# Rotary lanes on VectorE, expert weights in 8 KB runs, gather and scatter in rounded halves

## The chip, the cores and the metric

The kernel runs on one core of a Trainium2 chip. The metric is the device time of the program in microseconds (us), the median of several runs; less is better. Engines are named TensorE (products, PE in the profile, PEld its weight loads), VectorE (DVE), ScalarE (ACT), GpSimd (POOL) and SyncE (SP, which issues the transfers).

## The reference

512 tokens of width 1024 go through two blocks. The first block ends with an expert layer: 16 experts, each picks 64 tokens by a router's softmax, gathers them, computes `silu(x @ w_gate) * (x @ w_up) @ w_down`, scales by the gate and adds the rows back. The second block has two layers, each with three kinds of attention, a gated merge and a feed-forward part. Two of the attentions turn some lanes of queries and keys by position (rotary).

```python
aff = softmax(logits, axis=1); gate, idx = top_k(aff, 64)      # per expert
xg  = xn[idx]
y   = (silu(xg @ w_gate) * (xg @ w_up)) @ w_down * gate
out = zeros((n, d)).at[idx].add(y)
# rope: first `half` lanes x1, next `half` lanes x2
rot = concat([x1*cos - x2*sin, x2*cos + x1*sin])
```

All inputs and the output are float32.

## The kernel before

All data lies with features on the 128 partitions and tokens along the row. Each engine has a program of its own; they meet on semaphores. PSUM has eight banks of 128x512, handed out round robin in the order of the keys given to `Ring.begin`; a product's bank must be `vacant` (read by its last reader) before it is written and `filled` before it is read. Stages follow each other with a barrier between them: front, scan, mixer, router (`router`), experts (`experts`), layers (`layers`).

*Weights of the mixer and of the layers* come through a ring of slabs and are split into a rounded part (ScalarE, fp32r) and the rest (VectorE); a product is then three fp32r products. A plain float32 product is issued as two instructions; an fp32r product as one.

*Router.* It normalises the tokens, computes the affinities, transposes the tokens to rows (`xf_tok`, 128 tokens x 1024, four of them; ScalarE copies them out of PSUM) while VectorE searches the 64 best of each expert in eight rounds, and ends with `pick_pair` for the first pair: a matrix of zeros and ones, token by slot. During this stage SyncE fills 14 buffers with the first pieces of the experts' weights; three more are filled before it.

*Experts.* Eight pairs of experts. A weight matrix (1024x1024) comes in four pieces of 1 MB; each partition gets two runs of 4 KB (`piece_source`, lines 1469 to 1473). A pair has 3 x 4 x 2 = 24 pieces. They go through 17 buffers (`EARLY`: 3 in `xm`, 6 in `ring`, 8 in `kept`); SyncE issues a piece (line 1479) when the buffer's last piece has been read. The 64 slots of the two experts lie side by side, and their products go to the two halves of a bank (line 1723).

For each pair i TensorE does in order: the gate matrix g(i), the up matrix u(i), the gather of the next pair (tokens x pick as float32 products, `product`, line 231, to the tile `xg`), the placing (`placed`, line 1747: the gates of the pair turned over by a transpose), the turning of the hidden values (`turn`, line 1740), the scatter of the pair before (`scatter`, line 1757: eight tiles, each y x put as a float32 product), the down matrix d(i). In the last pair the scatter of pair 6 stands between the quarters of d. Gather, placing, turning and scatter share two banks, in that order. ScalarE applies silu (1795), copies the gathered tokens (1787), the gates (1803), the turned values (1808) and y (1814). VectorE multiplies the hidden values (1838), makes the pick for pair i + 2 (1493) and adds the eight scattered tiles to x (1823). GpSimd makes the gates (1853).

*Layers.* `layer_plan` writes out one order of events for all engines of a layer: weights' products (`feat`, `tok`, line 2262 through `chain`), attention units (`scores`, `turn`, `values`) with a lag of two units, and the rotary events `swap`: 11 in a layer (four tiles each of `dfq` and `dfk`, one `kr`, two `qr`). At a `swap` TensorE multiplies the tile by a permuting matrix (`dswap` or `mswap`, with the signs) into a bank; VectorE then takes bank x sin (2687), tile x cos (2688) and their sum (2690). VectorE also does the maxima for the softmax (2626), the combination of the two maps of a differential unit (2645) and the rest of each weight slab (2592).

Of the kernel before, what the change touches and what calls it, by code (L numbers as in the profile page):

```python
# [8 lines left out]
ALU = mybir.AluOpType  # L9
# [1480 lines left out]
def pick_pair(dve, core, b, p):  # L1490

    pair = [P, TT, 2, CAP]
    return dve.tensor_tensor(b.pick[:, p % 2, :, :].rearrange("p t (e s) -> p t e s", s=CAP),
# [4 lines left out]
def router(core, ctx, b):  # L1498
# [14 lines left out]
    work = core.sb("work", [EXPERTS, T], ctx)  # L1513
    best = core.sb("best", [EXPERTS, 8], ctx)
    names = ["rw_in", "rw_zero", "root_done", "scaled", "xf_done", "act_routed", "routed"]
    rw_in, rw_zero, root_done, scaled, xf_done, act_routed, routed = (sem(n) for n in names)
# [5 lines left out]
    with nc.Block() as block:  # L1522
# [52 lines left out]
        def _(act):  # L1575
# [16 lines left out]
            for t in range(TT):  # L1592
                for hh in (0, 1):
                    core.banks.filled(act, ("xt", t, hh))
# [49 lines left out]
        @block.gpsimd  # L1644
        def _(pool):
            pool.memset(rw[:, :, :], 0.0).then_inc(rw_zero, 1)


def experts(core, ctx, b):
# [12 lines left out]
    ys = core.sb("yslot", [2 * CAP, 2, D], ctx)  # L1662
    y_of = lambda i: ys[:, i % 2, :]
    put_of = lambda i: b.put[:, i % 2, :]
    gates = core.sb("gates", [P, 2, TT, P], ctx)
    xg_done, silu_done, hid_done, ht_done, y_done, pick_done, gates_done = (
        sem(n) for n in ("xg_done", "silu_done", "hid_done", "ht_done", "y_done", "pick_done", "gates_done"))
# [5 lines left out]
    mixed = [("xg", 0, 0), ("xg", 0, 1)]  # L1673
    for i in range(PAIRS):
        mixed += [("xg", i + 1, hh) for hh in (0, 1)] * (i + 1 < PAIRS) + [("put", i)] + [("ht", i, hh) for hh in (0, 1)]
        mixed += [("sc", i - 1, m) for m in range(KD)] * (i > 0)
    mixed += [("sc", PAIRS - 1, m) for m in range(KD)]
# [12 lines left out]
    with nc.Block() as block:  # L1690
# [6 lines left out]
        def _(pe):  # L1697
            to_tell = []

            def gather(i):  # L1700
                for hh in (0, 1):
                    key = ("xg", i, hh)
# [40 lines left out]
            def placed(i):  # L1743
                pe.wait_ge(gates_done, i + 1)
                mix_banks.vacant(pe, ("put", i))
                for t in range(TT):
                    last = pe.transpose(mix_ps(("put", i))[:, t * P:(t + 1) * P], gates[:, i % 2, t, :], core.c("ident"))
                last.then_inc(mix_banks.put(("put", i)), 1)

            def scatter(i, tiles=range(KD)):  # L1750
# [9 lines left out]
            gather(0)  # L1760
            for i in range(PAIRS):
# [1222 lines left out]
```

## Time and profile before

| | us |
|---|---|
| median of 3 runs (3330.38, 3335.8, 3336.05) | 3335.8 |
| the profiled execution | 3330.46 |
| its span, first to last instruction | 3328.7 |
| TensorE busy | 3159.6 (95%) |
| VectorE busy | 1371.3 (41%) |
| ScalarE busy | 1074.8 (32%) |
| GpSimd busy | 328.7 (10%) |

The mean granted clock of TensorE is 0.978 of full speed. The DMA moves 436.76 MB, 131 GB/s over the span. A busy TensorE is not TensorE at its peak: products overlap and their ends are modelled, so the spacing of the starts tells more than the mean duration. A reader looks for the stretch in which a change lies, and there for what each engine waits for.

### The profile page before, as it was taken

How to read it: one execution, taken by the hardware profiler on the slowest of the kernel's cores; microseconds unless marked ns; L12 is line 12 of the kernel's file. 1: busy time of each engine (PE TensorE's matmuls, PEld its weight loads, DVE VectorE, ACT ScalarE, POOL GpSimd, SP SyncE). 2: the span in 40 equal slices, each digit the busy share in tenths (PEclk: the TensorE clock that was granted, in tenths of full speed). 3: DMA queues.
4: the chain of work that ended last, by engine and by line, in shares of the span. 5: the costliest groups of instructions: out<-in, count | busy, mean ns of one | idle time of the engine just before them, and what ended most of it. 6: DMA issues, size and time to landing. Idle time of an engine off the chain costs nothing.

```text
span 3328.7 us, 38122 instructions
## 1 busy us (share of the span) xinstructions
PE 3159.6 (95%) x15150; PEld 2258.8 (68%) x15150; DVE 1371.3 (41%) x1843; ACT 1074.8 (32%) x1791; POOL 328.7 (10%) x262
## 2 busy tenths in 40 slices
PE   6989999979999999999999999998999999999998
PEld 3867777854444437775778688886776677868886
DVE  5676344340101135554334633334555333543333
ACT  3245332221100024455333322213445533232222
POOL 2455020000000000111110000000111210000000
PEclk9989999979999999999999999999999999999999
DMA  6011533449999972120222232233211122322222
GB/s 223 26 51 51 177 129 115 162 190 363 409 409 409 409 275 75 51 66 13 76 64 89 80 98 89 87 95 87 65 51 52 45 70 76 102 76 89 96 84 73
DMA packets 266257, 436.76 MB, mean 131 GB/s; under 512 B 9696, under 2 KB 180192, under 8 KB 265312
## 3 DMA queue, kind: packets, MB, share of 16 engines
q1 hardware_dynamic: 266080, 434.32, 37.1%
q8 instruction: 122, 2.00, 0.3%
q14 instruction: 55, 0.45, 0.0%
HBM read 432.19 MB, written 2.10 MB: 130 GB/s over the span
## 4 chain that ended last, share of the span: by engine, by line
PE 56%; DVE 3%; ACT 2%; DVEq 1%; issue 0%; DMA 0%; ACTq 0%; SPq 0%
PE bank L2262 47%; PE bank L2323 2%; PE bank L2340 2%; PE bank L2359 1%; PE bank L2299 1%; PE bank L1898 1%; DVE ring_r L2592 1%; PE bank L2354 1%; PE bank L2329 1%; ACT ring_r L2459 1%; DVE layers_norm_rstd L1930 1%; DMA ring<-in_w_in 0%; DVE layers_negmax L2626 0%; DVEq L2627 0%; DVE x L1933 0%
## 5 line engine op out<-in xcount | busy, mean ns | idle before, releaser
L2262 PE MATMUL bank<-experts_x_hi_r,ring_r 128*128 128x512 f32 x1720 | 576.5, 400 | 7.0 <-DVE ring_r L2592 7.0
L2262 PE MATMUL bank<-x_r,ring_r 128*128 128x512 f32 x1376 | 545.8, 397 | 0.0
L2592 DVE TENSOR_TENSOR ring_r<-ring,ring_r 128x2048 fp32r<-128x2048 f32 (+2 forms) x162 | 324.5, 2003 | 421.0 <-ACT ring_r L2459 420.0
L2459 ACT ACTIVATE ring_r<-ring 128x2048 fp32r<-128x2048 f32 (+2 forms) x162 | 272.5, 1682 | 476.3 <-PE bank L2262 456.4
L2262 PEld LDWEIGHTS bank<-experts_x_hi_r,ring_r 128*128 128x128 f32 x1720 | 323.8, 188 | 109.3 <-issue 25.7
L2262 PE MATMUL bank<-ring_r 128*128 128x512 f32 (+1 forms) x1224 | 387.5, 377 | 0.0
L2262 PE MATMUL bank<-layers_work_r,ring_r 128*128 128x512 f32 x1312 | 387.1, 396 | 0.0
L2262 PEld LDWEIGHTS bank<-x_r,ring_r 128*128 128x128 f32 x1376 | 259.1, 188 | 62.9 <-issue 1.4
L2771 POOL TENSOR_TENSOR layers_p<-layers_p,layers_recip 128x512 f32<-128x512 f32 (+2 forms) x160 | 145.0, 923 | 1560.9 <-DVEq L2636 1560.9
L2262 PEld LDWEIGHTS bank<-layers_work_r,ring_r 128*128 128x128 f32 x1312 | 246.0, 188 | 67.7 <-issue 7.9
L2262 PEld LDWEIGHTS bank<-ring_r 128*128 128x128 f32 x1224 | 224.1, 189 | 46.4
L2262 PE MATMUL bank<-layers_heads_out_r,ring_r 128*128 128x512 f32 x576 | 199.1, 395 | 0.0
L1080 DVE TENSOR_TENSOR ring_r<-ring,ring_r 128x2048 fp32r<-128x2048 f32 x32 | 77.7, 2430 | 191.1 <-ACT ring_r L1073 191.0
L1838 DVE TENSOR_TENSOR experts_hid<-experts_hid,bank 128x512 f32<-128x512 f32 x16 | 11.0, 687 | 330.8 <-PE bank L1723 330.8
L2752 DVE TENSOR_TENSOR layers_work<-layers_table,bank 128x512 f32<-128x512 f32 x44 | 30.2, 687 | 279.4 <-PE bank L2262 275.4
L2510 ACT ACTIVATE layers_p<-bank,layers_negmax 128x512 f32<-128x512 f32 x128 | 86.8, 683 | 175.0 <-DVEq L2630 174.7
L1174 PE MATMUL bank<-x_r,ring_r 128*128 128x512 f32 x384 | 124.5, 401 | 2.7 <-DVE mixer_ada_rows L1326 2.7
L2262 PEld LDWEIGHTS bank<-layers_heads_out_r,ring_r 128*128 128x128 f32 x576 | 108.1, 188 | 25.7
L1073 ACT ACTIVATE ring_r<-ring 128x2048 fp32r<-128x2048 f32 x32 | 61.3, 1916 | 192.6 <-PE bank L1174 188.0
L1723 PE MATMUL bank<-mixer_kept,experts_xg 128*64 128x512 f32 x480 | 119.0, 593 | 2.0 <-issue 1.5
L2626 DVE TENSOR_REDUCE layers_negmax<-bank 128x1 f32<-128x512 f32 x128 | 82.4, 685 | 92.6 <-PE bank L2329 48.7
L2323 PE MATMUL bank<-layers_work 64*128 64x512 f32 (+2 forms) x384 | 100.0, 597 | 3.9 <-issue 1.8
(400 smaller groups left out, 4790.7 us busy)
## 6 DMA issues: line engine op xcount, KB each, us to landing
ring<-in_w_in SPq DMA_DIRECT2D x74, 1024.0 KB, 5.3
ring<-in_w_ffn_in SPq DMA_DIRECT2D x44, 1024.0 KB, 5.1
mixer_kept<-in_w_up SPq DMA_DIRECT2D x33, 1024.0 KB, 18.4
mixer_kept<-in_w_down SPq DMA_DIRECT2D x28, 1024.0 KB, 18.6
mixer_kept<-in_w_gate SPq DMA_DIRECT2D x27, 1024.0 KB, 18.6
ring<-in_w_gate SPq DMA_DIRECT2D x24, 1024.0 KB, 18.5
ring<-in_w_down SPq DMA_DIRECT2D x23, 1024.0 KB, 18.4
ring<-in_w_ffn_out SPq DMA_DIRECT2D x32, 704.0 KB, 4.5
```

The lines of the kernel that those rows point to most:

```text
L1073: act.activation(r32(mixer_hi(core, p)), mixer_raw(core, p), ACT.Identity).then_inc(a.rounded, 1)
L1080: dve.tensor_tensor(r32(raw), raw, r32(mixer_hi(core, p)), ALU.subtract).then_inc(core.halves.put(MIXER_PIECES[p]), 1)
L1174: last = pe.matmul(out, r32(x), r32(y), start=half == 0 and k == step == 0, stop=half == 1 and k == 3 and step == 2)
L1723: mm = pe.matmul(ps((n, i, hh))[half, :], tokens[:, k, half], weight(key)[:, j * D + 512 * hh:j * D + 512 * hh + 512], start=k == 0, stop= ...
L2262: last = pe.matmul(out, lhs, rhs, start=start and k == 0, stop=stop and k == len(pairs) - 1)
L2323: last = pe.matmul(core.ps(key)[:, 0:nb * P], tile(left, a)[r, q], tile(right, a)[r, lo * P:(lo + nb) * P], start=True, stop=kind != "ml")
L2340: last = pe.transpose(core.ps(key)[:, b * P:(b + 1) * P], p[:, slot(u, j), b * P:(b + 1) * P], core.c("ident"))
L2459: act.activation(r32(whole(key, hi_at(i, key))), whole(key, raw_at(i, key)), ACT.Identity).then_inc(slab_round, 1)
L2510: act.activation(p[:, s, :], core.ps(key)[:, :], ACT.Exp, bias=bias, scale=SCALE[u[0]], accum_out=total)\
L2592: dve.tensor_tensor(r32(tile), tile, r32(hi), ALU.subtract).then_inc(done, 1)
L2626: dve.tensor_reduce(col, core.ps(key)[:, :], AX.X, ALU.max)
L2771: pool.tensor_tensor(p[:, s, 0:w], p[:, s, 0:w], recip[:, s:s + 1].broadcast_to([P, w]), ALU.mult)\
```

## The change

1. *Rotary.* The `swap` product on TensorE and its bank go. VectorE waits for ScalarE's copy of the tile, permutes its lanes within each group of 32 partitions (`stream_shuffle`) into `rot`, and multiplies by sin, whose table now carries the signs. `dswap` and `mswap` leave the constants (128 KB).
2. *Pieces.* The experts' weights are laid out ahead of the kernel so that each partition's share of a piece is one run of 8 KB.
3. *Gather and scatter.* The tokens are kept as a rounded part `xf_hi` (ScalarE, in the router) and the rest `xf_tok` (GpSimd). The gather is now two fp32r products for each of four token tiles and each half, into rows (`xr`); ScalarE copies the rows, TensorE turns them (`turn_rows`), ScalarE copies again. The y of a pair is a rounded part (ScalarE, scaled by the slot's gate) and the rest (VectorE); the put matrix is made zeros and ones by `Sign`, and the gate of each slot is its row's sum. The scatter is two fp32r products a tile.
4. *Order.* After u(i): placing, scatter tiles 0 and 1 of the pair before, turning, gather of the next pair, d(i). After d's first quarter the rows are turned, after its second and third the scatter tiles 2 to 4 and 5 to 7 follow.
5. *Memory.* `work` lies in `strips`, `hid` is also the rows' buffer, one gates buffer stands for two, and the scratch of dynamic DMAs is 1024.

```diff
+SCATTER = ((0, 1), (2, 3, 4), (5, 6, 7))
...
-    return w[2 * i + e].rearrange("(q j p) n -> p q j n", q=PIECES_A_MATRIX, j=ROWS_A_PIECE)[:, q, :, :]
+    return w[2 * i + e:2 * i + e + 1, q].rearrange("a p n -> (a p) n")
...
-    sp.dma_start(dst.rearrange("p (j n) -> p j n", j=ROWS_A_PIECE), piece_source(core.ins, key)).then_inc(b.pieces.put(key), 16)
+    sp.dma_start(dst, piece_source(core.ins, key)).then_inc(b.pieces.put(key), 16)
...
-                    act.activation(b.xf_tok[:, t, hh * 512:hh * 512 + 512], core.ps(("xt", t, hh))[:, :], ACT.Identity)\
+                    act.activation(b.xf_tok[:, t, half], core.ps(("xt", t, hh))[:, :], ACT.Identity)
+                    act.activation(r32(b.xf_hi[:, t, half]), core.ps(("xt", t, hh))[:, :], ACT.Identity)\
                        .then_inc(core.banks.done(("xt", t, hh)), 1)
+                act.drain().then_inc(tok_rounded, 1)
...
+            for t in range(TT):
+                pool.wait_ge(tok_rounded, t + 1)
+                pool.tensor_tensor(r32(b.xf_tok[:, t, :]), b.xf_tok[:, t, :], r32(b.xf_hi[:, t, :]), ALU.subtract)
...
+    for i in range(PAIRS):
+        mixed += [("put", i)] + scattered(i - 1, SCATTER[0]) * (i > 0) + both("ht", i)
+        mixed += (both("xr", i + 1) + both("xg", i + 1)) * (i + 1 < PAIRS)
+        mixed += (scattered(i - 1, SCATTER[1]) + scattered(i - 1, SCATTER[2])) * (i > 0)
+    mixed += scattered(PAIRS - 1, range(KD))
...
+                    key, cols = ("xr", i, hh), slice(512 * hh, 512 * hh + 512)
+                    mix_banks.vacant(pe, key)
+                    for t in range(TT):
+                        chosen = r32(b.pick[:, i % 2, t, :])
+                        pe.matmul(mix_ps(key)[:, :], chosen, r32(b.xf_hi[:, t, cols]), start=t == 0, stop=False)
+                        last = pe.matmul(mix_ps(key)[:, :], chosen, r32(b.xf_tok[:, t, cols]), start=False, stop=t == TT - 1)
+            def turn_rows(i):
+                for hh in (0, 1):
                     key = ("xg", i, hh)
+                    pe.wait_ge(rows_done, 2 * i + hh + 1)
                     mix_banks.vacant(pe, key)
                     for m in range(4):
-                        last = product(pe, mix_ps(key)[:, m * P:(m + 1) * P],
-                                       [every(b.xf_tok[:, t, :], 4 * hh + m) for t in range(TT)],
-                                       [b.pick[:, i % 2, t, :] for t in range(TT)])
+                        last = pe.transpose(mix_ps(key)[:, m * P:(m + 1) * P], every(xrows[:, :], 4 * hh + m), core.c("ident"))
...
-                    pe.matmul(mix_ps(key)[:, :], y_of(i)[:, m * P:(m + 1) * P], put_of(i), start=True, stop=True)\
+                    pe.matmul(mix_ps(key)[:, :], r32(every(y_hi[:, :], m)), r32(put_of(i)), start=True, stop=False)
+                    pe.matmul(mix_ps(key)[:, :], r32(every(y_lo[:, :], m)), r32(put_of(i)), start=False, stop=True)\
...
+            def among_down(i, q):
+                if q == 0 and i + 1 < PAIRS:
+                    turn_rows(i + 1)
+                if q in (1, 2) and i:
+                    scatter(i - 1, SCATTER[q])
...
+                placed(i)
+                if i:
+                    scatter(i - 1, SCATTER[0])
+                turn(i)
                 if i + 1 < PAIRS:
                     pe.wait_ge(pick_done, i + 1)
                     gather(i + 1)
-                placed(i)
-                turn(i)
-                if 0 < i < PAIRS - 1:
-                    scatter(i - 1)
                 pe.wait_ge(ht_done, 2 * i + 2)
+                matrix("d", i, d_banks, d_ps, ht, lambda q, i=i: among_down(i, q))
...
+                act.activation(put_of(i), mix_ps(("put", i))[:, :], ACT.Identity, accum_out=gate_of(i))\
+                   .then_inc(mix_banks.done(("put", i)), 1)
+                act.drain()
+                act.activation(r32(put_of(i)), put_of(i), ACT.Sign)
...
+                    act.activation(r32(y_hi[:, 512 * hh:512 * hh + 512]), d_ps(key)[:, :], ACT.Identity, scale=gate_of(i))
+                    act.drain().then_inc(act_half, 1)
...
+            def rest_of_y(i):
+                for hh in (0, 1):
+                    key, cols = ("d", i, hh), slice(512 * hh, 512 * hh + 512)
+                    dve.wait_ge(act_half, ACT_HALF["y"] + 4 * i + hh)
+                    dve.scalar_tensor_tensor(out=r32(y_lo[:, cols]), in0=d_ps(key)[:, :], scalar=gate_of(i),
+                                             in1=r32(y_hi[:, cols]), op0=ALU.mult, op1=ALU.subtract)\
+                       .then_inc(d_banks.done(key), 1)
+                    dve.drain().then_inc(y_done, 1)
...
                 if i:
                     scatter(i - 1)
+                rest_of_y(i)
...
-                        pe.wait_ge(copied, i * COPIES + copy_no[of] + 1)
-                        emit(e, [c2("dswap" if e[1][0] == "d" else "mswap")], [tile(e[1], e[2])])
...
-                        banks.filled(dve, e, i)
+                        dve.wait_ge(copied, i * COPIES + copy_no[of] + 1)
                         src, t = tile(e[1], e[2]), e[1][0] if e[1][0] == "d" else "m"
-                        dve.tensor_tensor(rot[:, :], core.ps(e)[:, :], c2(t + "sin"), ALU.mult).then_inc(banks.done(e), 1)
+                        dve.stream_shuffle(rot[:, :], src, SWAP_LANES[t])
+                        dve.drain()
+                        dve.tensor_tensor(rot[:, :], rot[:, :], c2(t + "sin"), ALU.mult)
                         dve.tensor_tensor(src, src, c2(t + "cos"), ALU.mult)
...
+    for n in ("w_gate", "w_up", "w_down"):
+        rows = f(n)[0].reshape(EXPERTS, PIECES_A_MATRIX, ROWS_A_PIECE, P, D)
+        g[n] = rows.transpose(0, 1, 3, 2, 4).reshape(EXPERTS, PIECES_A_MATRIX, P, EXPERT_PIECE)
```

## Rows read from the trace of the kernel before

**Rows 1.** The page: the chain that ended last, by engine, then by line.
```profile
PE 56%; DVE 3%; ACT 2%; DVEq 1%; issue 0%; DMA 0%; ACTq 0%; SPq 0%
PE bank L2262 47%; PE bank L2323 2%; PE bank L2340 2%; PE bank L2359 1%; PE bank L2299 1%; PE bank L1898 1%; DVE ring_r L2592 1%; PE bank L2354 1%; PE bank L2329 1%; ACT ring_r L2459 1%; DVE layers_norm_rstd L1930 1%; DMA ring<-in_w_in 0%; DVE layers_negmax L2626 0%; DVEq L2627 0%; DVE x L1933 0%
```

**Rows 2.** Windows: length, busy us (count) by engine, granted clock, DMA share, GB/s.
```profile
600.00:650.00 50.00, 50.00 (x218) 40.45 (x217) 15.11 (x13) 13.94 (x13) 0.00 (x0) 1.00 0.56 200
...
900.00:950.00 50.00, 49.00 (x213) 18.58 (x214) 6.01 (x8) 4.78 (x8) 1.05 (x1) 1.00 1.03 409
...
1205.00:1210.00 5.00, 5.00 (x22) 1.65 (x20) 1.50 (x2) 0.00 (x0) 0.00 (x0) 1.00 0.55 223
...
1380.00:1400.00 20.00, 17.25 (x107) 14.20 (x107) 12.02 (x31) 7.77 (x24) 4.15 (x6) 0.83 0.12 34
```

**Rows 3.** Timeline of the experts, TensorE: start, length, line, tiles, count [idle before].
```profile
892.92 7.38 PE L231 MATMUL bank<-mixer_pick,mixer_xf_tok 128*128 128x128 f32 x64 [0.37 <-issue]
...
900.14 0.60 PE L1747 MATMUL bank<-con,experts_gates 128*128 128x128 f32 x4
...
910.34 7.09 PE L1723 MATMUL bank<-mixer_kept,experts_ht 128*64 128x512 f32 x32
...
924.78 7.48 PE L1723 MATMUL bank<-ring,experts_xg 128*64 128x512 f32 x33 [0.49 <-issue]
...
1164.74 3.65 PE L1723 MATMUL bank<-mixer_kept,experts_xg 128*64 128x512 f32 x16 [0.49 <-issue]
```

**Rows 4.** Timeline of the experts' end and the layers' first transfer.
```profile
1189.54 3.65 PE L1723 MATMUL bank<-mixer_kept,experts_xg 128*64 128x512 f32 x16 [0.55 <-DMA mixer_kept<-in_w_up]
...
1212.81 3.65 PE L1723 MATMUL bank<-ring,experts_ht 128*64 128x512 f32 x16
...
1227.68 0.99 SPq L2208 DMA_DIRECT2D ring<-in_w_in  x2
```

**Rows 5.** Timeline of the first layer: a swap's product and what follows it.
```profile
1349.03 1.02 PE L2262 MATMUL bank<-layers_work,layers_con 128*128 128x512 f32 x2
...
1349.89 0.82 PE L2340 MATMUL bank<-con,layers_p 128*128 128x128 f32 x6
```

**Rows 6.** Groups of VectorE in the layers: count, busy us, mean ns, idle before.
```profile
L1930 DVE RECIPROCAL layers_norm_rstd<-layers_norm_rstd 128x512 f32<-128x512 f32 x5 | 16.8, 3353 | 17.7 <-ACTq L1959 17.7
...
L2687 DVE TENSOR_TENSOR layers_norm_rstd<-bank,layers_con 128x512 f32<-128x512 f32 x22 | 15.2, 690 | 29.9 <-PE bank L2262 28.9
...
L2584 DVE TENSOR_SCALAR layers_heads_out<-x,vec 128x512 f32<-128x512 f32 x8 | 3.9, 483 | 0.7 <-PEq L1690 0.4
```

**Rows 7.** Waits of TensorE in the layers: us in total, times, longest.
```profile
PE bank L2340 <- DVE layers_p L2645: 9.6, 4, 3.1
...
PE bank L2340 <- DVE layers_norm_rstd L2687: 4.0, 2, 2.2
```

**Rows 8.** Transfers, 760 to 1200 us: packets, MB, share of 16 engines.
```profile
q1 hardware_dynamic: 46621, 179.74, 102.4%
```

**Rows 9.** Transfers, 1237 to 1239.5 us, where the layers' constants come.
```profile
q1 hardware_dynamic: 71, 1.05, 99.1%
```

**Rows 10.** Transfers, 1831 to 1834.5 us, a slab of the layers.
```profile
q1 hardware_dynamic: 1012, 1.02, 84.8%
```

**Rows 11.** Timeline of the router's end and the experts' start.
```profile
725.40 0.60 ACT L1595 ACTIVATE mixer_xf_tok<-bank 128x512 f32<-128x512 f32 x1 [2.53 <-PE bank L1556]
...
741.60 0.69 DVE L1493 TENSOR_TENSOR mixer_pick<-con,mixer_pos 128x512 f32<-128x512 f32 x1
...
742.60 8.95 PE L231 MATMUL bank<-mixer_pick,mixer_xf_tok 128*128 128x128 f32 x64 [1.35 <-PEq L1522]
...
752.26 4.08 PE L1723 MATMUL bank<-xm,experts_xg 128*64 128x512 f32 x17 [0.72 <-ACTq L1789]
...
756.80 0.88 SPq L1479 DMA_DIRECT2D xm<-in_w_down  x2
```

**Rows 12.** The page: GpSimd's costliest group, mean ns of one.
```profile
L2771 POOL TENSOR_TENSOR layers_p<-layers_p,layers_recip 128x512 f32<-128x512 f32 (+2 forms) x160 | 145.0, 923 | 1560.9 <-DVEq L2636 1560.9
```

More of the change, by code:

```diff
@@ L1512, in router @@
     mask = core.sb("mask", [P, TT, EXPERTS], ctx)
-    work = core.sb("work", [EXPERTS, T], ctx)
+    work = strips[0:EXPERTS, :]
     best = core.sb("best", [EXPERTS, 8], ctx)
-    names = ["rw_in", "rw_zero", "root_done", "scaled", "xf_done", "act_routed", "routed"]
-    rw_in, rw_zero, root_done, scaled, xf_done, act_routed, routed = (sem(n) for n in names)
+    names = ["rw_in", "rw_zero", "root_done", "scaled", "xf_done", "act_routed", "routed", "tok_rounded"]
+    rw_in, rw_zero, root_done, scaled, xf_done, act_routed, routed, tok_rounded = (sem(n) for n in names)
     aff, pos = b.aff, b.pos
@@ L1672, in experts @@
     d_banks.begin([("d", i, hh) for i in range(PAIRS) for hh in (0, 1)])
-    mixed = [("xg", 0, 0), ("xg", 0, 1)]
+    both = lambda name, i: [(name, i, 0), (name, i, 1)]
+    scattered = lambda i, tiles: [("sc", i, m) for m in tiles]
+    mixed = both("xr", 0) + both("xg", 0)
     for i in range(PAIRS):
-        mixed += [("xg", i + 1, hh) for hh in (0, 1)] * (i + 1 < PAIRS) + [("put", i)] + [("ht", i, hh) for hh in (0, 1)]
-        mixed += [("sc", i - 1, m) for m in range(KD)] * (i > 0)
-    mixed += [("sc", PAIRS - 1, m) for m in range(KD)]
+        mixed += [("put", i)] + scattered(i - 1, SCATTER[0]) * (i > 0) + both("ht", i)
+        mixed += (both("xr", i + 1) + both("xg", i + 1)) * (i + 1 < PAIRS)
+        mixed += (scattered(i - 1, SCATTER[1]) + scattered(i - 1, SCATTER[2])) * (i > 0)
+    mixed += scattered(PAIRS - 1, range(KD))
     mix_banks.begin(mixed)
@@ L1746, in placed, with scatter @@
                 for t in range(TT):
-                    last = pe.transpose(mix_ps(("put", i))[:, t * P:(t + 1) * P], gates[:, i % 2, t, :], core.c("ident"))
+                    last = pe.transpose(mix_ps(("put", i))[:, t * P:(t + 1) * P], gates[:, t, :], core.c("ident"))
                 last.then_inc(mix_banks.put(("put", i)), 1)
-            def scatter(i, tiles=range(KD)):
+            def scatter(i, tiles):
                 if 0 in tiles:
@@ L1769, in _, with rows_of @@
                     gather(i + 1)
-                placed(i)
-                turn(i)
-                if 0 < i < PAIRS - 1:
-                    scatter(i - 1)
                 pe.wait_ge(ht_done, 2 * i + 2)
-                matrix("d", i, d_banks, d_ps, ht,
-                       (lambda q: scatter(PAIRS - 2, (2 * q, 2 * q + 1))) if i == PAIRS - 1 else None)
+                matrix("d", i, d_banks, d_ps, ht, lambda q, i=i: among_down(i, q))
                 while to_tell:
                     pe.drain().then_inc(to_tell.pop(0), 1)
-            scatter(PAIRS - 1)
+            scatter(PAIRS - 1, range(KD))
         @block.scalar
         def _(act):
+            def rows_of(i):
+                for hh in (0, 1):
+                    key = ("xr", i, hh)
+                    mix_banks.filled(act, key)
+                    act.activation(xrows[:, 512 * hh:512 * hh + 512], mix_ps(key)[:, :], ACT.Identity)\
+                       .then_inc(mix_banks.done(key), 1)
+                    act.drain().then_inc(rows_done, 1)
             def gathered(i):
@@ L1789, in gathered @@
                     act.drain().then_inc(xg_done, 1)
+            rows_of(0)
             gathered(0)
@@ L2033 @@
 LAMBDA_AT = ("tok", "nav", 0, 0)
+SWAP_LANES = {"d": [*range(8, 16), *range(8), *range(16, 32)], "m": [*range(16, 32), *range(16)]}
 LATENT_ROOT = {"q": 10, "kv": 6}
@@ L2103, in layers @@
             keys += turn_keys(e[1:])
-        elif e[0] != "level":
+        elif e[0] not in ("level", "swap"):
             keys += [("mean", e[1]), ("var", e[1])] if e[0] == "norm" else [e]
@@ L2841, in _rope_tables @@
 def _rope_tables(first, half, period):
-    cos, sin, swap = np.ones((P, T), np.float32), np.zeros((P, T), np.float32), np.zeros((P, P), np.float32)
+    cos, sin = np.ones((P, T), np.float32), np.zeros((P, T), np.float32)
     c, s = _rope(half)
@@ L2850, in _rope_tables @@
             cos[lo] = cos[hi] = c[j]
-            sin[lo] = sin[hi] = s[j]
-            swap[hi, lo] = -1.0
-            swap[lo, hi] = 1.0
-    return cos, sin, swap
+            sin[lo], sin[hi] = -s[j], s[j]
+    return cos, sin
 def _near_masks():
```

59 lines of the change are left out of this document (31 added, 28 removed).

## Prediction

> **What bounds the kernel now.** I read the page's chain first, then the experts by windows, timeline and transfers, then the waits of the layers. The chain covers 63% of the span, which is the layers, and 56 of it is TensorE, 47 on one line of products; VectorE has 3, ScalarE 2 [rows 1]. So in the layers, which begin at 1227.7 us [rows 4], a TensorE instruction that goes is time that goes, except where TensorE already waits for somebody.
>
> The experts, 752 to 1228 us, look the same by TensorE's busy share (49 of 50 us), but there the DMA runs at 409 GB/s with a share over 1 [rows 2], and two limits lie side by side. TensorE takes a pair of experts in 60.0 us: pair 3 begins at 924.78, pair 7 at 1164.74, so 239.96/4 [rows 3]. A pair's weights are 24 pieces of 1.049 MB, 25.2 MB, which at 409 GB/s take 61.5 us. The transfers are the slower of the two; 17 buffers (3 + 6 + 8 in the code) that are full when the stage begins hide it for seven pairs. They are used up at the end: TensorE's only wait for a weight, 0.55 us, is at 1189.5 [rows 4], and the DMA ends near 1207.7 (223 GB/s in 1205 to 1210, of 409 [rows 2]), 20 us before the layers begin. A faster TensorE in this stage will therefore mostly wait for weights; what moves the end is the transfers' rate, when they resume, and what is left after the last one.
>
> **The change part by part.** The sum is made against the profiled execution: 3330.5 us, span 3328.7. The median of the three runs is 3335.8 and they lie in two places (3330.4; 3335.8 and 3336.1); the forecast goes half way between, 2.6 us above the sum.
>
> *Rotary lanes.* 22 permuting products go, 11 a layer, each two instructions. One stands at 1349.03, and the next product of TensorE at 1349.89, so 0.86 us each and 18.9 us in all [rows 5]. VectorE gets 22 shuffles of 128x512 with a drain instead; its other three operations stay (22 of the first, 0.69 each [rows 6]). The trace has no shuffle. The nearest rows are 0.48 us (tensor by scalar), 0.69 (two tensors) and, far off, 3.35 (reciprocal) for the same tile [rows 6]; I take 0.69 and some 0.06 for the drain, 0.75. The Trainium skill ("VectorE: DVE Perf Modes", The perf-mode tier table) gives a shuffle one element a cycle, some 2400 ns for 2048, so an estimate of 0.6 to 0.7 for 512; by it the sum stays. No run here shows it yet.
>
> VectorE is only half busy, but it is on the path at three places a layer. (a) Once a layer TensorE waits for VectorE to read a swap's bank, 2.2 us at most [rows 7], and then works at the lower level for some microseconds (0.83 granted over 1380 to 1400 [rows 2]): that bank is no longer used, so the wait and part of the slow stretch go; I take 2.5 us a layer. (b, c) Twice a layer it waits for VectorE's combination of two attention maps, four times and 9.6 us in all [rows 7], which VectorE queues behind the rest of a slab and a swap. There the 0.86 that TensorE saves only lengthens its wait, and the shuffle comes on top: 1.6 us lost at each of four. So the layers give -18.9 - 5 + 6.4 = -17.5. With a 0.48 us shuffle it is -19; with 3.35, six places at 2.6 more, about -2. At most, with none of the four lost, -24. The constant transfer gets 128 KB shorter; it stands off the path, since the norm's chain lies beside it.
>
> *Pieces of 8 KB runs.* How long a packet takes depends on its length. In 760 to 1200 the queue's share of 102.4% of 16 engines over 440 us is 7209 us for 179.74 MB, which are 43,880 packets of 4 KB (the rest are small), 164 ns each [rows 8]. A stretch of the constants' 14.8 KB packets gives 16 x 2.5 x 0.991/71 = 558 ns [rows 9], and one of 1 KB packets 16 x 3.5 x 0.848/1012 = 47 [rows 10]. The line through 4 and 14.8 KB puts 8 KB at 314 ns, the line through 1 and 4 KB at 320, against 2 x 164 = 328: 2.4 to 4.3% less. I take 3.4%, some 423 GB/s. From when they resume, 192 - 17 = 175 pieces are still to come, 448.7 us at 409 GB/s; 3.4% of it is 15.2 us (10.8 to 19.3; from nothing to 28, if 8 KB gained as much as 14.8 KB's 6%). A pair's weights then take 59.4 us.
>
> The Trainium skill's "DMA: Bandwidth & Descriptors" (Bandwidth, Where 436 GB/s comes from) says that for loads from HBM a limit of about 358 GB/s a core binds; by that a longer run would bring nothing. The windows at 409 [rows 2] do not agree with the figure, but a limit on that side could stand at 409, and that is the first rival.
>
> *Gather and scatter, single pass.* Before, a gather is 64 instructions in 7.38 us, and from it at 892.92 to the third matrix at 910.34, gather, placing, turning and scatter, there are 17.4 us [rows 3]. After, gather and scatter are 16 rounded products of 512 columns each. Such products come at 218 in 50 us, 0.23 each [rows 2], so 3.7 us for either. Between the second and third matrix now stand the placing (0.60 [rows 3]), two scatter tiles, the turning, which waits for VectorE since the adds free its banks (two products of hid, a pick, two adds: five operations at 0.7 to 0.9 with their gaps, some 4 us from 892), a copy of ScalarE's, and the gather: the third matrix begins about 7.5 us after 892.9, not 17.4. Within it come the turning of the rows (eight turns, 1.3, as twice the placing) and six scatter tiles (12 x 0.23 = 2.8, and 1.2 of waiting for the adds). That is -9.9 + 5.3. TensorE's pair falls to about 55 us. Its one wait of some 2 us in a pair may set the clock to its lower level for a while, as at (a), whose window lost 2 to 3 us by it; even 2.5 us of that leave 57.5, under 59.4. So TensorE ends behind the transfers, and the 5 us a pair are hidden waiting.
>
> *The stage's start.* The first gather took 8.95 us from 742.60, 1.57 more than at 892.92, so it ran some 3.1 us at the lower level; the first matrix begins at 752.26, and the transfers resume at 756.80, with the first release [rows 11]. Sixteen rounded products with 3.1 us at half speed end near 747.8; two copies (0.60), two groups of four turns and two more copies follow in steps: the first matrix at about 750.4, -1.9 us (0 to -3). ScalarE's eight extra copies in the router (0.60 each, from 725.4 on) end near 736, GpSimd's four subtractions (two of 0.92 a tile) near 738.5; both lie beside VectorE's search, which ends with the pick at 742.3 [rows 11, 12]. If that cover were gone, each microsecond past 742.3 would be paid once.
>
> *Its end.* After the last landing TensorE has up to two quarters of the third matrix and six scatter tiles to do. It now ends its last matrix at 1216.46 [rows 4], 8.8 us behind; with the rounded scatter I get 7.8. From there to the layers it is 11.2 us; after, ScalarE's half (0.60), VectorE's rest (0.7), eight adds at 0.7 to 0.8 and two microseconds of waits and border, about 10.0. Together -2.2 (+1 to -5). The adds, rests and picks queue on VectorE in this order; nobody else waits for them.
>
> Sum: -17.5 - 15.2 - 1.9 - 2.2 = -36.8; 3330.5 - 36.8 = 3293.7, and 2.6 on top is 3296.
>
> **The rivals.**
> *The longer runs bring nothing* (0.14). For it: 409 GB/s stands to a few GB/s in every window, as a fixed limit would; against it: the constants' stretch ran at 420 (1.05 MB in 2.5 us [rows 9]). The experts then give only the start and the end, 4.1: 3296 + 15.2 = 3311.
> *TensorE becomes the bound* (0.10): the rate rises by 6% or more, and the stage ends with TensorE's 55 us pairs: 750.4 + 8 x 55.4 + 10 is 1204, so -24 instead of -19.3 in the stage, and with the layers at -24 a time of 3285.
> *The shuffle is dear* (0.08): over 2 us, and late at the six places of VectorE: the layers give -2 to -9, a time of 3305 to 3312.
> *The clock falls in the experts* (0.04), the slower side. With waits of 2 us between the matrices and shorter ones at every quarter, TensorE might be held at 1.2 GHz, where its products take twice as long. It decides from the point where a pair takes over 62.2 us, as 8 x 2.2 eats the layers' 17.5; that is 7 us more than 55, some 14 us of work at the lower level in each pair. Four such stretches as that of (a) would be needed; at 65 us a pair it gives 3330.5 + 40 - 17.5 = 3353, about 3355 on the runs' level. Against it: with the wait of 0.55 us at 1189.5 the later windows still show 1.00 [rows 2, 4], and a slowed TensorE has no waits for weights, so it is the cause that ends itself.
>
> **How the numbers follow.** The forecast has 0.64, 3296, its own range 3283 to 3308. The range of 8 in 10 takes in the rival of the unchanged rate and the faster one: 3281 to 3314. Within 0.2% (6.7 us, about what measurements of this kernel can tell from nothing) it ends only if two misses meet, no gain in rate and a dear shuffle: 0.04. Slower: 0.04. Faster: 0.92.
>
> **What would show it.** Right: TensorE waits for weights from about the fifth pair on, some 2 to 4 us a pair; the experts' windows show about 423 GB/s; the first matrix begins near 750.4; the layers begin near 1208; shuffles of 0.6 to 0.8 us; the wait at (a) gone and those at (b) and (c) longer. Wrong: windows still at 409; weights always there when TensorE comes; a granted clock under 0.95 in the experts; or a span of the layers shorter by less than 10 us.

## The result, and the profile after

The changed kernel takes 3322.6 us (median of 6 runs) where the kernel before took 3332.7 beside it, a ratio of 0.9970 with the 95% interval 0.9959 to 0.9981. The 3332.7 is the median of five runs; a sixth took 8852.1 us and is left out as a slow one. The forecast was 3296 with a range from 3281 to 3314: the sign is right, the time is outside, and of the expected 37 us about 10 came. The profiled execution is 3324.9, 5.5 under that of before.

| stretch (us, by the first instruction of each) | before | after | change | forecast |
|---|---|---|---|---|
| to the first gather | 742.6 | 744.3 | +1.7 | 0 |
| gather to first matrix | 9.66 | 7.55 | -2.1 | -1.9 |
| first matrix to layers | 475.6 | 463.3 | -12.2 | -15.2 and -2.2 |
| layers to the first norm's squares | 11.6 | 14.2 | +2.6 | 0 |
| attention units, both layers | 637.7 | 641.2 | +3.5 | -17.5 |
| the rest, to VectorE's last instruction | 1447.6 | 1448.6 | +1.0 | 0 |

The first row is chance: over the thirteen profiles of this study it lies between 739.2 and 744.3, in the three with the router of before between 740.5 and 743.8. The chain of waits still lies on TensorE, 55% where it was 56 [rows 1].

Windows of the kernel after, columns as in [rows 2] (length, busy us and count of PE, PEld, DVE, ACT, POOL, then granted clock, DMA share, GB/s):
```profile
900.00:950.00 50.00, 47.85 (x218) 20.25 (x216) 9.30 (x13) 6.15 (x11) 1.48 (x1) 1.00 1.01 421
...
1195.00:1200.00 5.00, 4.95 (x21) 1.96 (x22) 1.41 (x2) 0.00 (x0) 0.00 (x0) 1.00 0.14 54
...
1243.19:1561.45 318.26, 302.59 (x1624) 221.72 (x1625) 173.22 (x354) 152.02 (x330) 45.58 (x54) 0.96 0.15 51
2275.51:2598.45 322.94, 302.82 (x1625) 220.71 (x1625) 172.89 (x354) 151.97 (x330) 45.58 (x54) 0.96 0.20 57
...
1370.00:1390.00 20.00, 15.67 (x94) 12.88 (x95) 12.75 (x33) 7.01 (x21) 2.95 (x5) 0.74 0.05 14
1430.00:1450.00 20.00, 14.62 (x96) 12.29 (x95) 11.39 (x21) 8.50 (x25) 2.08 (x2) 0.83 0.00 1
```
The experts' weights now arrive at 421 GB/s, 409 before. The two long windows are the attention units of layer 1 and layer 2; the same stretches of the kernel before are these:
```profile
1253.18:1570.79 317.61, 308.88 (x1646) 223.71 (x1646) 163.52 (x332) 151.93 (x330) 46.02 (x54) 0.98 0.16 51
2286.94:2607.06 320.12, 308.28 (x1647) 222.46 (x1647) 163.54 (x332) 151.78 (x330) 46.02 (x54) 0.98 0.20 58
```
Here the whole loss can be read. 22 product instructions are gone in each layer (1646 to 1624), 18.9 us in both by the spacing in [rows 5]. But TensorE's busy time fell by 11.7 only (617.2 to 605.4) at a granted clock of 0.96, not 0.98, so 7.1 us of the saving went into slower products; and its idle time in the stretches rose from 20.6 to 35.8, by 15.2. -18.9 + 7.1 + 15.2 is the +3.5 of the table. VectorE got 9.7 and 9.4 us more to do. The window at 0.83 in [rows 2] has its like here in one at 0.74, and at the next place, 1430 to 1450, stands another at 0.83.

Waits of TensorE after, first in the experts, then in the layers (total us, times, longest), columns as in [rows 7]:
```profile
PE bank L1745 <- DMA mixer_kept<-in_w_up: 8.8, 8, 1.3
...
PE bank L1745 <- DMA ring<-in_w_up: 4.5, 4, 1.3
...
PE bank L2393 <- DVE layers_p L2693: 17.2, 8, 5.4
...
PE bank L2376 <- DVE layers_heads_out L2746: 8.1, 4, 3.3
...
PE bank L2393 <- ACT layers_work L2523: 3.4, 2, 1.7
```
The wait for the swap's bank, 4.0 us in [rows 7], is gone as foreseen. In its place TensorE waits 8.1 us for the copy that VectorE makes of a unit's output (1.1 before) and 3.4 for ScalarE, and the wait for the combination went from 9.6 to 17.2.

VectorE at the longest of these waits (timeline: start, length, line, tiles, idle before):
```profile
1427.59 0.21 DVE L2687 TENSOR_SCALAR layers_recip<-layers_recip,layers_lam 128x1 f32<-128x1 f32 x1
1430.81 2.29 DVE L2640 TENSOR_TENSOR ring_r<-ring,ring_r 128x2048 fp32r<-128x2048 f32 x1 [3.01 <-ACT ring_r L2507]
1433.03 0.01 DVE L2736 LOAD_MASK_SELECT layers_norm_rstd<-layers_work  x1
1433.03 0.72 DVE L2736 STREAM_SHUFFLE layers_norm_rstd<-layers_work 128x512 f32<-128x512 f32 x1
1433.83 0.69 DVE L2738 TENSOR_TENSOR layers_norm_rstd<-layers_norm_rstd,layers_con 128x512 f32<-128x512 f32 x1
1434.44 0.68 DVE L2739 TENSOR_TENSOR layers_work<-layers_work,layers_con 128x512 f32<-128x512 f32 x1
1435.20 0.69 DVE L2741 TENSOR_TENSOR layers_work<-layers_work,layers_norm_rstd 128x512 f32<-128x512 f32 x1
1436.01 0.75 DVE L2693 SCALAR_TENSOR_TENSOR layers_p<-layers_p,layers_recip 128x512 f32<-128x512 f32 x1
```
The reader is to see an order, not a load. VectorE stands idle 3.01 us for ScalarE's rounding of a slab, then does the slab's rest, then the swap of `dfk` tile 3 (2.98 us with its gaps), and only then the combination on which TensorE has been waiting for 5.38 us (its row stands last in the next fence). In the plan the event that carries the slab (`tok.dfv.0.1`) stands just ahead of the swap; the same pair stands at 1375.95, where TensorE waits 3.00 us, and both again in layer 2.

Timeline of TensorE at the end of the experts, with the layers' first transfer, and at the wait just told:
```profile
1178.06 3.65 PE L1745 MATMUL bank<-mixer_kept,experts_xg 128*64 128x512 f32 x16 [1.32 <-DMA mixer_kept<-in_w_up]
...
1201.55 3.65 PE L1745 MATMUL bank<-ring,experts_ht 128*64 128x512 f32 x16
1206.88 0.50 PE L1779 MATMUL bank<-mixer_put_r,experts_y_hi_r 128*128 128x512 f32 x1 [1.67 <-DVEq L1876]
...
1215.03 1.01 SPq L2261 DMA_DIRECT2D ring<-in_w_in  x2
...
1436.82 1.11 PE L2393 MATMUL bank<-con,layers_p 128*128 128x128 f32 x4 [5.38 <-DVE layers_p L2693]
```
Where TensorE waited for a weight once in [rows 4] (0.55 us), it now waits 13 us in the stage, up to 1.3 us a quarter, the last time at 1178.06. From that product on nothing is missing, and it still takes 37.0 us to the layers.

The last piece of the experts' weights, its issue and its way to landing, first before, then after:
```profile
1191.64 2.35 SPq L1479 DMA_DIRECT2D ring<-in_w_down  x1
ring<-in_w_down SPq DMA_DIRECT2D x1, 1024.0 KB, 19.6
...
1171.70 2.13 SPq L1480 DMA_DIRECT2D ring<-in_w_down  x1
ring<-in_w_down SPq DMA_DIRECT2D x1, 1024.0 KB, 26.0
```
It lands at 1211.2 before and at 1197.7 after. Counted from the first matrix that is 459.0 and 445.9 us: the transfers gained 13.1, and the way from the last landing to the layers grew by 0.9, which makes the table's -12.2.

### The profile page after: what moved, and what is told of

The parts are those of the page before. It is cut to its first block, busy times and chain, and to the rows that moved or that the text cites. A ratio compares the mean times of both kernels' runs of the same rounds, so it can differ in the third digit from the quotient of the medians.

```text
span 3323.1 us, 37559 instructions
## 1 busy us (share of the span) xinstructions
PE 3115.0 (94%) x14786; PEld 2227.2 (67%) x14786; DVE 1400.5 (42%) x1903; ACT 1096.4 (33%) x1831; POOL 339.7 (10%) x266
## 4 chain that ended last, share of the span: by engine, by line
PE 55%; DVE 4%; ACT 2%; DVEq 1%; issue 1%; ACTq 0%; DMA 0%; SPq 0%
PE bank L2315 46%; PE bank L2376 2%; PE bank L2393 1%; PE bank L2412 1%; PE bank L2352 1%; PE bank L1950 1%; DVE ring_r L2640 1%; ACT ring_r L2507 1%; PE bank L2407 1%; PE bank L2382 1%; DVE layers_norm_rstd L1982 1%; DMA ring<-in_w_in 0%; PE bank L2290 0%; DVE layers_negmax L2674 0%; DVEq L2675 0%
```

## The experiments

The theory after this reading: the layers lost because VectorE's order, not TensorE's load, sets the units' stretch at a few places. The rival: the saved products count, and the layers lost by something else in the change. For the experts: are the two limits, TensorE's pair and the transfers, one behind the other, or side by side?

All times below are medians, with the ratio to the kernel before beside them on the same chip and its 95% interval. The kernel before had a median of 3330.8 to 3331.1 there, some 2 us under that of the first comparison, so ratios are the better measure against the change's 0.9970.

**The rotary part alone** (on the kernel before).
```diff
-                        dve.tensor_tensor(rot[:, :], core.ps(e)[:, :], c2(t + "sin"), ALU.mult).then_inc(banks.done(e), 1)
+                        dve.stream_shuffle(rot[:, :], src, SWAP_LANES[t])
+                        dve.drain()
+                        dve.tensor_tensor(rot[:, :], rot[:, :], c2(t + "sin"), ALU.mult)
...
```


> The kernel before with the rotary part of the change alone (lanes permuted on VectorE, no swap products). Theory (VectorE's chain): in the units' stretch TensorE waits for VectorE, whose chain of slab rest, swap and combine now carries the 0.74 us shuffle; the 18.9 us of products that go come back as waits and as time at the lower clock. Time 3334 to 3340 (0 to +6 on 3334), TensorE idle in the two units' stretches up by 6 to 9 us a layer. Rival (the prediction's sum, and the layers lost by something else that the change did): 3317 (-17.5). The layers begin where they did (near 1227.7) by both.

Measured: 3331.4, ratio 1.0006 (0.9997 to 1.0015). The units' stretches: 639.9 us (637.7), TensorE idle 35.3 (20.6), 7.3 more a layer. So this part alone brings nothing, and the loss in the units' stretches is its own.

**All but the rotary part** (the change, with the swap products back).


> The changed kernel with its rotary part undone (swap products on TensorE again). Theory: the 7.1 us that the layers became longer go with it, or at least the 3.5 us of the two units' stretches: 3315 to 3319 against 3322.6. Rival (the prediction's sum): the products come back, 3340.

Measured: 3312.1, ratio 0.9951 (0.9939 to 0.9964). Better than the whole change by 10 us in the medians, by 6 in the ratios, whose intervals overlap by a little; the units' stretches are 636.4, 4.8 under the change. The rival's 3340 is far off; the theory's range is missed too, by 3 us at its lower end. In the profiles the rest of the difference is in the experts (461.2 against 463.3 from first matrix to layers), at the layers' entry (11.6 against 14.2) and in the gates' stretch of layer 2 (311.1 against 314.5), which have the same code in both, so only the 4.8 us can be put down to the rotary part.

**The pieces alone.**


> The kernel before with the experts' pieces as 8 KB runs alone. Theory (transfers set the experts, 409 to 421 GB/s): their last landing comes about 13 us sooner, 3320 to 3323. Rival (TensorE's 59.7 us a pair is as long as the transfers then are, and it starts 2 us later without the new gather): only 8 to 11 us sooner, 3324 to 3327, with few waits for weights.

Measured: 3327.8, ratio 0.9995 (0.9986 to 1.0003): nothing that can be told from zero, less than even the rival had. Its window of the experts:
```profile
760.00:1180.00 420.00, 409.39 (x2010) 183.74 (x2007) 49.82 (x68) 38.81 (x65) 6.28 (x6) 1.00 1.01 421
```
The rate is there (421), but TensorE is busy 409.4 of 420 as before and has no wait for a weight in the stage. Counted from the first matrix, the last piece lands 14.3 us sooner than before, at 444.7, and the layers still begin after 474.9 us, 475.6 before.

**Gather, scatter and order alone** (4 KB runs).


> The kernel before with gather, scatter and the order of the experts' steps alone; pieces of 4 KB runs and products for the rotary lanes as before. Pieces alone brought 0.7 us between the first matrix and the layers (475.56 to 474.89). Theory (two limits side by side: TensorE's 60.0 us a pair and the transfers' 61.5 behind 17 full buffers): TensorE is faster but the transfers stay at 409 GB/s, so only the start and a little of the end come: 3326 to 3330, TensorE with 15 to 25 us of waits for weights. Rival (TensorE alone was the bound, the rate is of no account): all of the stage's 14 us, 3316 to 3319.

Measured: 3325.4, ratio 0.9982 (0.9973 to 0.9992), just under the theory's 3326.
```profile
760.00:1180.00 420.00, 384.89 (x1738) 157.59 (x1735) 58.79 (x82) 53.54 (x93) 9.98 (x7) 1.00 1.03 408
```
```profile
PE bank L1745 <- DMA mixer_kept<-in_w_up: 11.1, 8, 1.5
...
PE bank L1745 <- DMA ring<-in_w_up: 7.2, 6, 2.2
...
PE bank L1745 <- DMA xm<-in_w_up: 4.7, 4, 1.5
```
TensorE has 24.6 us less to do, and waits 23.0 us for weights at 408 GB/s. The stage takes 474.5. So each half alone moves the stage by about 1 us, and both together by 12.2 in the change and 14.3 in the run without the rotary part, whose experts have the same code. Two limits that end within about 1 us of each other in the kernel before fit this, in spite of 60.0 us a pair for TensorE and 61.5 for the transfers [rows 2, 3]: the 17 buffers that are full at the start can make up the difference.

**Swaps ahead of the slab's rest** (the change, one line of the plan turned).
```diff
-        return [a[0], a[1], q[0], b[0], q[1], b[1], k[0], v[0], k[1], v[1], v[2], v[3]]
+        return [a[0], a[1], q[0], b[0], q[1], b[1], k[0], k[1], v[0], v[1], v[2], v[3]]
```


> The changed kernel with one line of the plan turned: the swaps of the second and fourth dfk tile stand ahead of the dfv tokens' products, so that VectorE does them (2.9 us) while it waits 3.0 us for ScalarE's rounding, not behind the slab's rest. Theory (VectorE's chain is the bound there): the waits of 3.00 and 5.38 us in each layer fall by up to 2.9 us each, 11.6 us in all, and some time at the lower clock with them: 3308 to 3314 against 3322.6. Rival (ScalarE's rounding and the banks set these waits, VectorE's swap only stands beside them): 3320 to 3325.

Measured: 3303.0, ratio 0.9924 (0.9909 to 0.9938), better than expected. VectorE at the same place, in this kernel:
```profile
1420.79 0.74 DVE L2736 STREAM_SHUFFLE layers_norm_rstd<-layers_work 128x512 f32<-128x512 f32 x1
1421.61 0.69 DVE L2738 TENSOR_TENSOR layers_norm_rstd<-layers_norm_rstd,layers_con 128x512 f32<-128x512 f32 x1
1422.22 0.68 DVE L2739 TENSOR_TENSOR layers_work<-layers_work,layers_con 128x512 f32<-128x512 f32 x1
1422.97 0.69 DVE L2741 TENSOR_TENSOR layers_work<-layers_work,layers_norm_rstd 128x512 f32<-128x512 f32 x1
1423.78 2.29 DVE L2640 TENSOR_TENSOR ring_r<-ring,ring_r 128x2048 fp32r<-128x2048 f32 x1
1425.99 0.75 DVE L2693 SCALAR_TENSOR_TENSOR layers_p<-layers_p,layers_recip 128x512 f32<-128x512 f32 x1
```
The swap's input was there; the swap now fills the 3.0 us in which VectorE stood idle, the rest follows without a gap, and TensorE waits 2.49 us where it waited 5.38. The units' stretches fell by 15.3 us to 625.9: 11.4 of TensorE's idle time and 3.8 of time at the lower clock. This settles that VectorE's order was the bound there.

**The same order with swap products on TensorE.**


> As the run with all but the rotary part (3312), with the same turned line of the plan as in the run of swaps ahead of the rest (3303), so that the two differ by the rotary part alone, now with the swap off the wait. Theory (VectorE's chain ate the saved products): with the chain relieved the products on TensorE cost something again; here only the waits of 1.86 and 2.75 us in each layer go, 3304 to 3308, so the lanes on VectorE are worth 1 to 5 us of their 18.9. Rival 1 (order was all, the lanes are worth nothing in any order): 3301 to 3304. Rival 2 (with the order mended the 18.9 us count in full): 3316 to 3322, the order brings nothing to products on TensorE.

Measured: 3302.3, ratio 0.9911 (0.9899 to 0.9923). The first rival holds: in this order, too, lanes and products cost the same (0.7 us apart in the medians, 3.5 for the products in the stretches), and all of the gain was the order's.

**No shuffle** (the change, but the sine is multiplied on lanes that were not permuted).
```diff
-                        dve.stream_shuffle(rot[:, :], src, SWAP_LANES[t])
-                        dve.drain()
-                        dve.tensor_tensor(rot[:, :], rot[:, :], c2(t + "sin"), ALU.mult)
+                        dve.tensor_tensor(rot[:, :], src, c2(t + "sin"), ALU.mult)
```


> The changed kernel without its 22 shuffles: the sine is multiplied on the lanes as they stand, so the rotary result is another. VectorE then has the three operations that it had before, and TensorE no swap products: a shuffle at no cost. Theory (VectorE's chain): the waits of TensorE at the swaps fall to about what they were with products plus the product's own 0.86, 3310 to 3314, no better than the run that keeps the products (3312). Rival (the prediction: the products' 18.9 us come off TensorE and only the shuffle's price stood against them): 3293 to 3300. Second rival (VectorE's load is of no account): 3321 to 3324.

Measured: 3311.3, ratio 0.9941 (0.9929 to 0.9953): the theory's value. With no shuffle and no product the kernel is no faster than with the products. The units' stretches take 635.6 us, 5.6 under the change's and only 2.1 under those of before, though 18.9 us of products are gone: the shuffle was a part of the loss, and the smaller one. VectorE is not quite as it was with products in this run, since its rotary work is 61.1 us where it was 47.6; the last section tells why. So the run bounds the shuffle's part, and does not show what a rotary part without cost for VectorE would bring.

**One product a step** (the change; each step of the plan has one of the df tiles' products, and the swap stands ahead of it and of the rest).
```diff
-        return [a[0], a[1], q[0], b[0], q[1], b[1], k[0], v[0], k[1], v[1], v[2], v[3]]
+        return [[a[0]], [q[0], a[1]], [q[1], b[0]], [b[1]], [k[0], v[0]], [k[1], v[1]], [v[2]], [v[3]]]
...
```


> The changed kernel with the df tiles' eight products of each half set one to a step, and each swap ahead of its step's product and of the slab's rest, where it stood behind it or in a step without a product. Theory (VectorE's chain and steps in which TensorE has too little to do while VectorE has a swap): beyond the 3303 of the run with swaps ahead of the rest, the waits of 0.88, 1.67, 0.62 and 2.5 us in each layer shrink: 3294 to 3300. Rival (what is left of the waits is ScalarE's and the units' own): 3301 to 3305.

Measured: 3289.8, ratio 0.9878 (0.9863 to 0.9892), again more than expected. The wait for the copied outputs is down to 0.7 us in all.

**The same with swap products.**


> The plan of the 3290 run (one product a step, swaps ahead of it), with the rotary part undone: swap products on TensorE. Theory (lanes on VectorE gain as much as the order takes VectorE off TensorE's path; 0 in the old order, 0 with two swaps moved): here most of the waits at the df swaps are gone on either path, so the 16 products of the df tiles' 0.86 us count: 3299 to 3305. Rival (the lanes are worth nothing in any order): 3288 to 3293.

Measured: 3295.9, ratio 0.9896 (0.9883 to 0.9910), between the two expectations: now the lanes are worth 6.2 us by the medians, 11.0 in the units' stretches (609.3 and 620.3).

**The latent swap moved** (one product a step, and in both layers tile 5 of the latents and its swap ahead of tile 4).
```diff
-    latent = [("feat", "lat", 0), ("feat", "lat", 1), ("msq", "kv")] + [("feat", "lat", m) for m in range(2, 6)]
-    latent += [("msq", "q"), ("swap", "kr", 0)] + [("mv", t) for t in range(TT)]
+    latent = [("feat", "lat", 0), ("feat", "lat", 1), ("msq", "kv")] + [("feat", "lat", m) for m in (2, 3, 5)]
+    latent += [("swap", "kr", 0), ("feat", "lat", 4), ("msq", "q")] + [("mv", t) for t in range(TT)]
...
```


> The kernel of the 3290 run with the latent tiles' order turned too (tile 5 ahead of tile 4, its swap beside the product of tile 4), so that the last swap that stands in a step with a short product (the wait of 2.7 us in each layer) has 5.5 us of TensorE's work beside it. Theory: 5 to 8 us, 3282 to 3286. Rival (the units' own chain sets that wait): 3287 to 3292.

Measured: 3281.1, ratio 0.9847 (0.9833 to 0.9861), the best of all: 1.5% under the kernel before and 41.5 us under the change. Waits and units' stretches of this kernel:
```profile
PE bank L2394 <- DVE layers_p L2694: 2.4, 4, 0.9
...
PE bank L2377 <- DVE layers_heads_out L2747: 0.7, 2, 0.4
```
```profile
1237.24:1536.51 299.27, 295.75 (x1625) 216.12 (x1625) 173.28 (x354) 151.91 (x330) 45.64 (x54) 0.99 0.17 54
2250.72:2555.43 304.71, 297.66 (x1624) 217.63 (x1625) 172.93 (x354) 151.86 (x330) 45.64 (x54) 0.99 0.21 61
```
VectorE works as long as in the change (173 us a layer), but TensorE waits 2.4 us for the combination, not 17.2, is idle 10.6 us in the stretches, not 35.8, and has its clock back at 0.99.

**The same with swap products.**


> The order of the run with the latent swap moved too, with swap products on TensorE in place of lanes on VectorE. Theory: with TensorE hardly waiting at swaps on either path, nearly all 18.9 us of products count: 14 to 19 us over the run with lanes in this order. Rival (lanes worth nothing): within 3 us of it.

Measured: 3292.6, ratio 0.9892 (0.9876 to 0.9909): 11.5 us over the run with lanes, 14.2 in the units' stretches. A little less than the theory had, and no longer nothing.

The four orders side by side (us, and the ratio to the kernel before; the stretches from one profile each):

| order | lanes on VectorE | products on TensorE | lanes less products, in the units' stretches |
|---|---|---|---|
| as in the change | 3322.6 (0.9970) | 3312.1 (0.9951) | +4.8 |
| two swaps ahead of the rest | 3303.0 (0.9924) | 3302.3 (0.9911) | +3.5 |
| one product a step | 3289.8 (0.9878) | 3295.9 (0.9896) | -11.0 |
| latent swap moved too | 3281.1 (0.9847) | 3292.6 (0.9892) | -14.2 |

The same replacement is a loss or, in the stretches, a gain of three quarters of the 18.9 us, by where the swaps stand in VectorE's queue and, in the last two orders, which products stand beside them.

## Why the prediction was right or wrong

*Rotary lanes: the step that failed.* -17.5 was forecast; alone it measured +0.6 (ratio 1.0006). The shuffle was sized rightly: 0.736 us mean and 0.014 for its mask, against 0.75. The estimate of 0.6 to 0.7 that the forecast worked out from the Trainium skill ("VectorE: DVE Perf Modes", The perf-mode tier table) lies 0.04 to 0.14 under it. In the run without the shuffle the units' stretches are 5.6 us shorter, so its price is not the step that failed: most of the 21 us between -17.5 and +3.5 lies elsewhere. What failed is the sentence that a TensorE instruction that goes is time that goes, except where TensorE already waits, with that exception then sized as four places at 1.6 us. The excepted places were more and longer:
- At (a) the forecast let the wait go, and 2.5 us a layer with it. The bank's wait did go, but VectorE, behind the same slab's rest, is then late with the next thing, the copy of a unit's output: 2.18 and 0.56 us became 0.88, 1.67, 0.62 and 3.00 in layer 1. The 0.88 and the 3.00 are waits for that copy; the 1.67 and the 0.62 are waits for ScalarE, and what sets those was not tested. "Where a stall goes, what is late next" was not asked on the waiting engine's own queue.
- At (b) 3.10 became 5.38, and at (c) 1.86 became 2.72, again in layer 1, +2.3 and +0.9 for 1.6 each: the right mechanism and nearly the right sum.
- Together TensorE's idle time grew by 7.6 us a layer, where the sum had 3.2 less 2.5. The traces fit this reading: what TensorE saves between two such waits, anywhere, goes into the next one. The sum let only the 0.86 at the place itself be lost.
- The clock was counted as a gain (the slow stretch at (a) goes); it became a loss of 7.1 us. In the run with the swaps ahead of the rest the idle time fell by 11.4 and the busy time with it by 3.8, so the slower clock went with the longer waits; that these alone cause it was not tested.

*Pieces: the mechanism right, the term a little too large.* 423 GB/s forecast, 421 measured. One run of 8 KB takes 1.011 x 16 x 420 us over 21,537 packets, 315 ns (328 for two of 4 KB); the lines through the profile's rows had 314 to 320. Transfers of the kernel after, 760 to 1180 us:
```profile
q1 hardware_dynamic: 24232, 176.43, 101.1%
```
That is 2.9% more rate for 3.4, and up to the last landing the stage is 13.1 us shorter for 15.2 forecast. The limit of about 358 GB/s a core on loads from HBM that the Trainium skill's "DMA: Bandwidth & Descriptors" (Where 436 GB/s comes from) states does not agree with these windows, and less at 421 than at 409; the page's Bandwidth section has it as each core's share when both cores of a pair stream, and this kernel runs on one core.

*Gather and scatter.* That the transfers would then be the later of the two, and TensorE wait for weights from the middle of the stage on, came as written, and the granted clock stayed at 1.00 there, against the fourth rival. What the text left out is how far the two parts need each other: it gave the whole 15.2 to the pieces, and alone they gave 0.7.

*The start.* -1.9 forecast, -2.1 measured (9.66 to 7.55); the first seven products stood 0.42 to 0.56 us apart, the later ones 0.23, and the extra copies and subtractions stayed hidden.

*The end: wrong, -2.2 forecast.* The forecast tied the end to the last piece, and put that at 1207.7 by the rate of a window; the trace of the kernel before has the landing at 1211.2, 3.5 us later. From there to the layers it is 17.3 us, 16.5 before. The trace shows the last wait at 1178.06, for a piece of the up matrix; after it stand a quarter's products (3.65), 4.7 us to the first product of the third matrix at 1186.45, four quarters with six scatter tiles to 1205.2, and 9.8 to the layers. The third matrix can't start before the hidden values, so it ran at TensorE's pace, without a wait for a weight, and ended 7.5 us after the last landing where it ended 5.3 after it before. The forecast had 8.8 falling to 7.8: the 7.8 is near by luck, since the time that it was counted from was not the landing. The last stretch, 9.8 for 10.0, was right.

*Not foreseen:* the layers' entry. In three profiles with the old scatter it takes 11.56 or 11.57 us; in ten with the new one 11.56 to 14.23, the median 12.85. In the profile of the change TensorE works at the lower level from 1208.45 to 1211.5 (0.63 us a product, then 0.40 again) behind gaps of 1.67 and 0.37 us, and once more in the norm's first products. That the gaps cause it was not tested.

*The rivals.* None of them was this. The third (a dear shuffle) had the place right, the six places where VectorE is late, but asked for a shuffle of over 2 us where it is 0.74.

## What to carry to other kernels

Before moving work to a half idle engine, look at which wait ends last on that engine's own queue: an engine busy 42% of the time can still be the one that is late, and a removed instruction of the bound engine is worth only the time in which nobody else was late. When a wait on such an engine stands ahead of work whose input is ready, turn the two; here one line of the plan was worth 10 to 20 us, the whole change 10, and only with more such turns did the replacement pay. Two limits within a per cent of each other have to be moved together: here each alone gave 1 us and both gave 12 to 14.

## What the runs showed of the hardware

The run without the shuffle gave back much less of VectorE's time than the shuffle's 16.2 us. Groups of VectorE after:
```profile
L2738 DVE TENSOR_TENSOR layers_norm_rstd<-layers_norm_rstd,layers_con 128x512 f32<-128x512 f32 x22 | 18.0, 820 | 2.1 <-issue 0.4
...
L2739 DVE TENSOR_TENSOR layers_work<-layers_work,layers_con 128x512 f32<-128x512 f32 x22 | 16.7, 759 | 0.0
L2736 DVE STREAM_SHUFFLE layers_norm_rstd<-layers_work 128x512 f32<-128x512 f32 x22 | 16.2, 736 | 0.1
```
and without the shuffle:
```profile
L2736 DVE TENSOR_TENSOR layers_norm_rstd<-layers_work,layers_con 128x512 f32<-128x512 f32 x22 | 25.0, 1137 | 5.0 <-ACTq L2524 3.3
...
L2737 DVE TENSOR_TENSOR layers_work<-layers_work,layers_con 128x512 f32<-128x512 f32 x22 | 20.9, 948 | 0.0
```
The same products of two tiles take 0.69 us by themselves and up to 1.58 here. The timeline of that kernel shows with what:
```profile
1343.36 2.06 POOL L2820 TENSOR_TENSOR layers_p<-layers_p,layers_recip 128x384 f32<-128x384 f32 x2 [7.67 <-DVEq L2684]
```
```profile
1343.37 1.37 DVE L2736 TENSOR_TENSOR layers_norm_rstd<-layers_work,layers_con 128x512 f32<-128x512 f32 x1
1344.66 1.31 DVE L2737 TENSOR_TENSOR layers_work<-layers_work,layers_con 128x512 f32<-128x512 f32 x1
```
Each of the long ones stands beside GpSimd's scaling of a unit, and each of 0.68 or 0.69 has none; the scaling is longer too, 2.06 us for two where it is 1.61 in the change. The shuffle, with one input, is 0.76 at 1360.81 with GpSimd beside it. The Trainium skill ("SBUF — State Buffer", Who interferes with whom) says that a VectorE instruction with two inputs in SBUF contends with a GpSimd instruction that reads SBUF, and one with at most one such input does not, outside the modes that take both ports. The traces agree: in the kernel before, the sine's product took one input from a PSUM bank and was 690 ns on average [rows 6], the 12 of 22 that ran beside GpSimd's scaling included (691 to 692); taking the tile from SBUF made it 1137. Removing a product can so make the instruction behind it dearer, and a shuffle ahead of it can hide part of that by letting GpSimd finish first (10 of the 22 sine products run beside GpSimd with the shuffle, 16 without): VectorE's rotary work is 47.6 us with products, 66.1 with lanes and 61.1 without the shuffle.
